# Filler products of an RWKV inverse level: one place instead of two

## What was changed

Before, each level had two places with fillers: behind the P1 of direction 1 (2, 2, 2, 2 and 4 products in the five levels), and behind the D of direction 1 (4, 4, 3, 2 and 2). Now all of a level's fillers (6, 6, 5, 4 and 6) stand behind its D. Their number in each level, `front` and `gate` are the same; in level 2, two fillers still stand ahead of `gate`.

```diff
             AHEAD = (2, 4, 8, 11)
-            per_level = ((0, 2, 0, 4), (0, 2, 0, 4), (0, 2, 0, 3), (0, 2, 0, 2), (0, 4, 0, 2))
-            FED = [AHEAD[3] + sum(sum(per_level, ())[:n]) for n in range(21)]
+            per_level = (6, 6, 5, 4, 6)
+            FED = [AHEAD[3] + sum(per_level[:n]) for n in range(6)]
...
                         mm.then_inc(S(f"P1_in{d}"), 1)
-                        feed(p, FED[4 * (n - 1) + d], FED[4 * (n - 1) + d + 1])
                         if d == 1 and n in (3, 4) and more:
                             front(p + 1, 2 * n - 5)
...
                         mm.then_inc(S(f"D_in{d}"), 1)
-                        f0, f1 = FED[4 * (n - 1) + 2 + d], FED[4 * (n - 1) + 3 + d]
-                        if (n, d) == (2, 1):
-                            feed(p, f0, f0 + 2)
-                            gate(p)
-                            f0 += 2
-                        feed(p, f0, f1)
+                    f0 = FED[n - 1]
+                    if n == 2:
+                        feed(p, f0, f0 + 2)
+                        gate(p)
+                        f0 += 2
+                    feed(p, f0, FED[n])
                     if n in (2, 3) and more:
                         front(p + 1, 2 * n - 4)
...
-                feed(p, FED[20], ROUND[0])
+                feed(p, FED[5], ROUND[0])
```

## The program it belongs to

```python
def rwkv7_scan(r, w, k, v, kk, a, s0):
    def step(S, inp):
        r_t, w_t, k_t, v_t, kk_t, a_t = inp
        sa = jnp.einsum("bhvk,bhk->bhv", S, -kk_t)
        S = S * w_t[:, :, None, :] + sa[..., None] * (kk_t * a_t)[:, :, None, :] + v_t[..., None] * k_t[:, :, None, :]
        return S, jnp.einsum("bhvk,bhk->bhv", S, r_t)
...
r, k, v, wd_f, wd_b, ad, gd = jnp.split(u, RWKV_SPLITS, axis=-1)   # u = h @ w_in, shifted
y_f, s_f = rwkv7_scan(r, heads(decay_f), k, v, kk, a, s0_f)
y_b, s_b = rwkv7_scan(rev(r), rev(heads(decay_b)), rev(k), rev(v), rev(kk), rev(a), s0_b)
```

## Where the time went without the edit

| | |
|---|---|
| three timed runs | 2304.68, 2311.43, 2314.29 us; median 2311.43 |
| the profiled execution | 2312.1 us, its span 2310.1 us |
| TensorE matmul busy | 2124.0 us, 92% of the span |
| VectorE, ScalarE, GpSimd busy | 837.7, 402.2, 157.3 us |
| P1 products (L1354) | 1920 records, from 552.3 to 1145.8 us of the span |

### Its profile

The page is one execution under the profiler, slowest core; times in us unless marked ns, Lnnn a source line. Parts: engine busy times, 40 slices in busy tenths (PEclk is TensorE's granted clock), DMA queues, the critical chain, the costliest instruction groups (busy, mean ns, idle before and its releaser), DMA issues. The chain is left out here.

```text
span 2310.1 us, 38354 instructions
## 1 busy us (share of the span) xinstructions
PE 2124.0 (92%) x16411; PEld 1067.5 (46%) x16411; DVE 837.7 (36%) x1839; ACT 402.2 (17%) x810; POOL 157.3 (7%) x186
## 2 busy tenths in 40 slices
PE   6899999899999999999999799899988998899886
PEld 2355555456666666666665433233322432243222
DVE  2244443534566666666431212122222221222113
ACT  2122221222233233323111110001000100010002
POOL 0000111101111101100101000000000000000000
PEclk9999999999999999999999899999999999999998
DMA  9956999832111121211225399999999999999996
GB/s 383 356 184 207 340 349 345 286 87 70 42 50 43 44 52 40 52 34 50 56 77 168 149 368 413 413 413 413 413 413 414 412 413 412 413 412 413 413 413 257
DMA packets 270321, 594.00 MB, mean 257 GB/s; under 512 B 24893, under 2 KB 165463, under 8 KB 249047
## 3 DMA queue, kind: packets, MB, share of 16 engines
q1 hardware_dynamic: 252759, 524.61, 61.0%
q0 software_dynamic: 17408, 67.11, 7.5%
HBM read 586.86 MB, written 4.82 MB: 256 GB/s over the span
## 5 line engine op out<-in xcount | busy, mean ns | idle before, releaser
L2050 PE MATMUL bank<-w_early,picked 128*64 128x512 f32 x1024 | 244.8, 623 | 43.9 <-DMA w_early<-exp_w_up 41.8
L1231 PE MATMUL bank<-arena,w_rkv 128*128 128x384 f32 x736 | 271.7, 502 | 4.4 <-ACT raw_rkv L1468 4.4
L2229 DVE TENSOR_TENSOR x_sum<-x_sum,bank 128x512 f32<-128x512 f32 x180 | 115.5, 684 | 319.9 <-PE bank L2030 319.9
L2074 PE MATMUL bank<-arena,hid 128*64 128x512 f32 x768 | 174.9, 604 | 13.1 <-issue 11.3
L2050 PE MATMUL bank<-arena,picked 128*64 128x512 f32 x768 | 175.4, 598 | 3.8 <-DMA arena<-exp_w_up 3.3
L1231 PEld LDWEIGHTS bank<-arena,w_rkv 128*128 128x128 f32 x736 | 130.1, 189 | 89.7 <-issue 17.4
L2050 PEld LDWEIGHTS bank<-w_early,picked 128*64 128x64 f32 x1024 | 78.2, 142 | 201.7 <-issue 201.3
L832 PE MATMUL bank<-arena,w_xz 128*128 128x384 f32 x448 | 155.3, 494 | 0.4 <-DMA w_xz<-w_in 0.4
L2116 ACT COPY gu<-bank 112x512 f32<-112x512 f32 x32 | 17.2, 589 | 660.8 <-PE bank L2050 660.8
L1203 POOL TENSOR_TENSOR WI<-WX,cst 128x384 f32<-128x384 f32 x80 | 81.1, 1028 | 592.1 <-DVE WX L1673 385.2
L832 PEld LDWEIGHTS bank<-arena,w_xz 128*128 128x128 f32 x448 | 81.6, 190 | 78.3 <-issue 29.3
(11 more groups left out here) (417 smaller groups left out, 2722.5 us busy)
## 6 DMA issues: line engine op xcount, KB each, us to landing
arena<-exp_w_down SPq DMA_DIRECT2D x96, 1024.0 KB, 18.8
w_ada<-w_ada POOLq DMA_DIRECT2D x64, 1024.0 KB, 8.5
w_early<-exp_w_gate SPq DMA_DIRECT2D x64, 1024.0 KB, 18.4
w_early<-exp_w_up SPq DMA_DIRECT2D x64, 1024.0 KB, 18.6
arena<-exp_w_gate SPq DMA_DIRECT2D x48, 1024.0 KB, 18.8
arena<-exp_w_up SPq DMA_DIRECT2D x48, 1024.0 KB, 18.7
w_ada<-w_ada SPq DMA_DIRECT2D x32, 1024.0 KB, 11.3
w_exp<-exp_w_down SPq DMA_DIRECT2D x32, 1024.0 KB, 23.6
```

The source lines that it names most:

```text
L1231: mm = pe.matmul(ps[feed_bank(i)][:, 0:T], spare[:, n] if first else w[:, m % 3, n % 8], hT[:, n % KC], start=(n % KC == 0), stop=(n % KC ...
L2050: mm = pe.matmul(ps[b][COLS[j], :], picked[:, k, at:at + 64], halves[j][:, c * 1024 + b * 512:c * 1024 + (b + 1) * 512], start=(k == 0), s ...
L2074: mm = pe.matmul(ps[4 + b][COLS[j], :], hid[:, f], wd[:, n * 512:(n + 1) * 512], start=(f == 0), stop=(f == 7))
L2229: V.tensor_tensor(y, y if e else x, ps[(LAST_BANKS[i // 2 % 4] if e == LAST else 6) + i % 2][:], ALU.add).then_inc(S("added"), 1)
```

## Expected

The prediction took TensorE, busy 137.25 of 140 us at the full clock, to bound the kernel where the change acts. Its terms, -5 - 4 + 3 + 7 = +1 us, gave 2312 us, range 2302 to 2321 us.

## Measured

The kernel needs nearly the same time, 0.17% less.

| | before | after |
|---|---|---|
| timed executions | 20, median 2310.95 us | 20, median 2306.19 us |
| after / before | | 0.9983, 95% interval 0.9976 to 0.9991 |
| span of the profiled execution | 2310.1 us | 2307.2 us |
| RWKV stretch, first P1 to the end of the last level 5 | 599.44 us | 596.83 us |

By the ratio the change is worth 3.9 us (2.1 to 5.5 us by the interval; the two medians lie 4.8 us apart), a gain under half a per cent. The spans of the two profiled executions differ by 2.9 us, of which 2.6 us lie in the RWKV stretch, within that interval; the other 1.3 us up to 3.9 are not assigned.

What follows compares the result with a forecast made beforehand.

Steps and rivals of the forecast that it cites:

- idle head of level 5: Start of level 5: P1 of direction 1 idle 0.60 us for VectorE's X, to be covered by four fillers: -4 us.
- The fillers behind P1 removed: Some 26 filler blocks vanish at about 0.2 us each, levels 3 and 4 mostly keeping a `front` product: -5 us.
- The price of 0.2 us for a block: Block of two fillers: 1.49 us to D, 1.35 of it work at 0.34 us a record; P1 side about 0.1 us.
- D waiting for its copy in levels 1 to 4: D may almost directly follow P1, so waiting for ScalarE's copy costs at most 0.1 us a level: +3 us.
- the way to 2329 us: Both directions' D wait for copies, 0.4 us in 40 levels, no level 5 gain; slower by over 0.5%: chance 0.14.
- D waiting for late copies in level 5: Level 5: ScalarE's table load and sigmoid come first, so TensorE stands about 1.2 us in some six pairs: +7 us.

## Review

### Why the prediction was wrong

It forecast 2312 us, 1 us slower than its median of before, and no measurable change; measured was 3.9 us faster (2.1 to 5.5). The main cause of the measured gain is that TensorE changes less often between its small 64x64 products and the large fillers: 40 filler blocks in the RWKV part are gone, worth 0.16 to 0.20 us each by the lengths of the levels, 7.1 us together. A second gain, 5.7 us, is the idle head of level 5, now filled. ScalarE's late copies in level 5 take 8.8 us back.

- **The fillers behind P1 removed: the term was too small, and this is the step that failed.** The prediction gave 26 blocks 0.2 us each, -5 us, charged up to 0.1 us a level for D (the second products of a level) waiting for ScalarE's copy of P1 (the first products), +3 us, and gave levels 3 and 4 nothing, on the ground that they mostly keep a product of `front` (a projection of the next pair) in the middle. That makes -2 us together; by the levels it is -7.1 us. In levels 3 and 4 the product of `front` is large for TensorE (384 columns in, 64x128 weights), and going from fillers to it cost a change as well. Level 3 of one pair on TensorE, before and after:

```profile
808.12 1.56 PE L1231 MATMUL bank<-arena,w_rkv 128*128 128x384 f32 x4
809.60 0.91 PE L1236 MATMUL bank<-lora,lw 64*128 64x384 f32 x2
```

```profile
808.05 0.91 PE L1236 MATMUL bank<-lora,lw 64*128 64x384 f32 x2
```

Before, the block of four filler records took 1.48 us ahead of `front`; as part of the longer block at the level's end the same four records add 1.29 us (3.33 against 2.04 us for ten and six records). So levels 3 and 4 save 0.20 us each, 2.8 us in the 14 levels that the prediction counted as nothing. A pair saves 0.17 + 0.16 + 0.20 + 0.20 + 0.16 = 0.89 us, eight pairs 7.1 us; for pairs 6 and 7 this takes over what pairs 0 to 5 show. That an extra block costs time even where nothing waits was shown by putting one between the two D of levels 1, 3 and 4: 0.36 us in each level, and the kernel went from 0.9983 to 1.0008 of before.

- **The price of 0.2 us for a block** came out near the net value of 0.16 us by luck. It rested on 0.34 us a record, from a row of eight whose first step takes 0.43 us; the others take 0.32 us. With 0.32 us a record, the 1.49 us from the start of a block to D hold 0.20 us beside the work, not 0.14. With the 0.1 us on the side of P1 a block cost about 0.30 us, and without it D waits 0.14 us for its copy, which leaves 0.16 us.
- **The idle head of level 5: right mechanism, too small.** P1 of direction 1 waited for X from VectorE, which was ready at 823.11, 0.10 us before that P1 started. The bracket reads 0.60 us, but by the starts P1 and what follows took 2.36 instead of 1.54 us: 0.82 us, in seven pairs 5.7 us and not 4. The idle time in brackets begins where the last record ends, 0.22 us behind its start, while P1 of direction 1 otherwise starts 0.05 us behind the last record of direction 0, and so it understates what the block lost. With level 5 put back and all else changed the head stayed filled, and the kernel ran at 0.9964.
- **D waiting for its copy in levels 1 to 4: right in levels 1 and 2, no wait in levels 3 and 4.** The prediction gave 3 us. Where nothing stands between P1 and D (levels 1 and 2, and all levels of pair 7), D started 0.14 us behind the end of the first copy, the same as in level 5 where it plainly waits, and 0.19 us behind the last P1 record instead of 0.05 us: about 0.14 us in each of 18 levels, 2.5 us, read from the starts and isolated by no run. This is already taken off in the 0.16 us above. In levels 3 and 4 `front` stands between, and the copy had ended 0.94 us before D. D of direction 1 never waited for its copy, so the way to 2329 us was closed.
- **D waiting for late copies in level 5: right, a little small.** 1.2 us in six pairs was forecast, 7 us. It was 1.44 us by the bracket and 1.47 us by the starts, 8.8 us. Moving the copy of the raw projection and the sigmoid with its table load behind the two copies took it away: level 5 fell from 8.67 to 7.20 us. With level 5 alone changed, the level went from 8.28 to 8.67 us.
- **Two waits not foreseen.** In level 2 `gate` needs a product of VectorE. TensorE now reached it before that product ended (800.83 us, `gate` from 800.88 in one pair), 0.61 us behind the last filler instead of 0.41. That is 0.2 us in each of pairs 1 to 5, and `gate` started 0.35 and 0.75 us later behind the last filler in pairs 6 and 7: 2.1 us together. And before, the products behind level 5 had waited 0.10 us in seven pairs for the last X (829.87 us, products from 829.97); with six fillers behind D instead of two that is gone, 0.7 us.

Summed: -7.1 - 5.7 - 0.7 + 8.8 + 2.1 = -2.6 us, as much as the RWKV stretch of the trace is shorter. For pairs 0 to 5 the terms are borne out level by level, 1.0 us together; that the whole agrees as well is partly chance, as the rest lies mostly in and beside pair 6, where the granted clock differed: from 1030 to 1040 us it was 0.83 before and 1.00 after. The 1.3 us up to the measured 3.9 us are inside the interval and no run assigns them.

The table load that delays the copies took 1.28 us in every row, and ScalarE went on 0.02 us later. The Trainium skill, in "ScalarE: Activation LUTs", section "What ACT_TABLE_LOAD costs", gives about 1283 ns for the load, which the trace agrees with, and about 1380 ns of drain beside it for each switch, which it does not: the copy ahead ended at 821.89, the load ran from 821.90, and the sigmoid started at 823.20.

### What to carry to other kernels

Where an engine is busy nearly all the time, count its changes between kinds of work as well as its waits: a filler block has a price of its own, and fillers in one place are cheaper than in two, if nothing waits in the place left empty. Here taking a block out gained 0.16 to 0.20 us net, and putting one in where nothing waits cost 0.36 us. Decide that place by place: levels 1 to 4 each saved their block, though level 2 gave it back to the wait of `gate`, and the fifth lost, because there the other engine had 2.3 us of other work ahead of the awaited copy. The better cure was to let that engine do the awaited copy first, not to hide its lateness.

### What the runs showed of the hardware

The price of a block, at the full clock: inside a run the large float32 records start 0.32 us apart, and their weights are loaded ahead. Behind the last of them, the loads of the 64x64 weights do not run ahead. The weight loader (PEld) of the kernel before, around the block of level 2:

```profile
797.70 0.94 PEld L1231 LDWEIGHTS bank<-arena,w_rkv 128*128 128x128 f32 x4
799.18 0.13 PEld L1365 LDWEIGHTS bank<-WX,WI 64*64 64x64 f32 x1 [0.55 <-issue]
```

The last large load ended at 798.64, then the loader stood for 0.55 us, and D's weights came at 799.18, with D's first matmul at 799.19. From the last large record to that matmul are 0.42 us instead of 0.32. At the entry, the second record follows the first after 0.43 us instead of 0.32 us. Together that is the 0.20 us of levels 3 and 4. Between two small blocks a third part is added: the first large record starts 0.15 us behind the last 64x64 record, where P1 of direction 1 starts 0.05 us behind the last record of direction 0. By these starts a block between small products costs about 0.30 us. Levels 1 and 2 gained only 0.16 us of it, as D then started 0.14 us behind the end of its copy, later than the stream of small products would have let it. The block put between the two D, where nothing waits, cost 0.36 us.

The Trainium skill, in "TensorE: Matmul & The Clock Gate", section "The mechanism", says that a weight load is pulled ahead of running matmuls if it goes to row groups that do not conflict or to the background weight buffer. The run of large records agrees with that, each next load beginning 0.32 us before its own matmul; that the 64x64 loads behind them do not go ahead is seen, but why was not isolated by a run.
